# Block masks of seven heads divided between GpSimd and VectorE, with the order of steps planned anew

**Profile.** One profiled execution on the slowest core, in us unless ns is written; L12 is line 12 of the kernel. 1 busy time (PEld: TensorE's weight loads), 2 busy tenths in 40 slices (PEclk: granted clock), 3 DMA queues, 4 the chain that ended last, 5 costly groups with the idle time before them and its releaser, 6 DMA issues.

```text
span 1922.1 us, 53508 instructions; the slowest of 8 cores (1912.1 to 1922.1 us)
## 1 busy us (share of the span) xinstructions
PE 1820.9 (95%) x18408; PEld 1201.3 (63%) x18408; DVE 1282.7 (67%) x2659; ACT 1175.2 (61%) x2267; POOL 277.9 (14%) x298
## 2 busy tenths in 40 slices
PE   7458999999999999999999999999999999999999
PEld 2113455666676757585848586786886878754444
DVE  2696722568778787889788787667675556664333
ACT  3224438788888788889797756557566566630000
POOL 2101510111111111100010351111011002310000
PEclk9667999999999999999999999999999999999999
DMA  9999231313121312212131324334332214786554
GB/s 276 301 340 332 87 116 51 89 51 92 54 87 56 93 51 53 91 41 87 53 92 45 90 84 132 104 100 135 93 95 67 68 46 129 203 226 163 151 156 138
DMA packets 122152, 226.80 MB, mean 118 GB/s; under 512 B 11554, under 2 KB 69154, under 8 KB 116258
## 3 DMA queue, kind: packets, MB, share of 16 engines
q1 hardware_dynamic: 108452, 202.41, 35.5%
q10 hardware_dynamic: 13440, 20.98, 3.1%
HBM read 198.05 MB, written 25.30 MB: 116 GB/s over the span
## 4 chain that ended last, share of the span: by engine, by line
PE 81%; DMA 7%; DVE 6%; issue 3%; ACT 1%; SPq 1%; POOL 0%; DVEq 0%; ACTq 0%; POOLq 0%
PE ps L1478 23%; PE ps L1482 20%; PE ps L1459 12%; PE ps L1522 6%; PE ps L1498 6%; PE ps L1536 6%; DMA RP<-w_ada_t 4%; PE ps L1377 4%; PE ps L1549 2%; DMA stg<-w_in_s 2%; DVE BMX L1075 1%; PE ps L1488 1%; DMA M<-w_ada_g 1%; DVE M L1302 1%; PE ps L1427 1%
## 5 line engine op out<-in xcount | busy, mean ns | idle before, releaser
L1478 PE MATMUL ps<-W,hT 128*128 128x128 bf16 x8192 | 536.0, 219 | 0.7 <-DVE RP L1220 0.7
L1482 PE MATMUL ps<-hT,W 128*128 128x512 bf16 x2048 | 521.9, 380 | 1.7 <-DVE RP L1220 0.7
L959 ACT ACTIVATE P<-ps,small 128x512 bf16<-128x512 f32 (+3 forms) x640 | 388.1, 622 | 179.8 <-PE ps L1498 173.6
L1478 PEld LDWEIGHTS ps<-W,hT 128*128 128x128 bf16 x8192 | 481.1, 98 | 23.2 <-issue 8.4
L1269 DVE TENSOR_TENSOR P<-P,mask 128x512 bf16<-128x512 bf16 (+1 forms) x320 | 207.4, 663 | 169.0 <-ACT P L959 168.0
L734 POOL CAST W<-stg 128x1024 bf16<-128x1024 f32 x136 | 151.4, 1139 | 1055.7 <-PE ps L1482 502.6
L1302 DVE TENSOR_SCALAR_CACHE_REDUCE M<-RI,small 128x384 uint8<-128x384 f32 (+7 forms) x196 | 282.7, 1474 | 1.2 <-DVE small L1312 0.5
L1482 PEld LDWEIGHTS ps<-hT,W 128*128 128x128 bf16 x2048 | 184.3, 98 | 156.4 <-issue 10.9
L1522 PE MATMUL ps<-RP,P 128*128 128x129 bf16 x2176 | 225.5, 220 | 10.3 <-DVE yt L1282 4.2
L1005 ACT ACTIVATE RI<-ps 128x512 bf16<-128x512 f32 (+3 forms) x426 | 211.3, 531 | 37.0 <-PE ps L1536 35.9
L1498 PE MATMUL ps<-RP 128*128 128x128 bf16 x2176 | 221.3, 219 | 2.0 <-ACT RI L1005 0.6
(11 more groups left out here) (140 smaller groups left out, 1911.8 us busy)
## 6 DMA issues: line engine op xcount, KB each, us to landing
stg<-w_in_s SPq DMA_DIRECT2D x144, 512.0 KB, 5.1
RP<-w_ada_t SPq DMA_DIRECT2D x32, 1024.0 KB, 10.4
M<-w_ada_g SPq DMA_DIRECT2D x64, 256.0 KB, 3.5
BMX<-x SPq DMA_DIRECT2D x42, 256.0 KB, 4.6
out<-sd ACTq DMA_DIRECT2D x42, 256.0 KB, 4.8
RI<-xt SPq DMA_DIRECT2D x8, 1024.0 KB, 13.1
stg<-w_out SPq DMA_DIRECT2D x16, 512.0 KB, 6.1
M<-w_out SPq DMA_DIRECT2D x16, 512.0 KB, 7.0
```

What stands on the lines that cost most here:

```text
L959: e.activation(out=Pt[k % 4][:, 128 * b0:512], in_=PS[n % 3][:, 128 * b0:512], func=AF.Exp, bias=biasc[:, 16 * h + v:16 * h + v + 1], scal ...
L1478: ins = e.matmul(out=bank[:, qh * 128:(qh + 1) * 128], lhsT=hT[:, dh, tb * 128:(tb + 1) * 128], rhs=W[r][:, dh, :], start=(dh == 0), stop= ...
L1482: ins = e.matmul(out=bank, lhsT=W[r][:, dh, :], rhs=hT[:, dh, i * 512:(i + 1) * 512], start=(dh == 0), stop=(dh == 15))
```

**Starting point.**

- median of 3 runs: 1924.83 us (1922.68 to 2031.25)
- profiled execution, its own time: 1923.89 us
- span of its slowest core, which the profile shows: 1922.1 us
- PE busy: 1820.9 us (95%)
- DVE busy: 1282.7 us (67%)
- ACT busy: 1175.2 us (61%)
- POOL busy: 277.9 us (14%)
- chain that ended last: PE 81%, DMA 7%, DVE 6%, issue 3%, ACT 1%
- block masks on DVE, L1261: x252, 79.6 us, first and last start at 392.5 and 1063.2 us
- weight conversion on POOL, L734: x136, 151.4 us, mean 1139 ns
- mean granted clock of the cores: 0.972 to 0.976

**Computes.**

```python
# B = 8 sequences (one per core), L = 2048 tokens, 8 + 8 heads of 128
def _hybrid_layer(x, c, ...):
    shift, scale, gate = jnp.split(silu(c) @ w_ada + b_ada, 3, axis=-1)
    h = _rms_norm(x, g_norm) * (1.0 + scale[:, None, :]) + shift[:, None, :]
    qa, ka, va, za, q_idx, k_idx, w_idx, qb, kb, vb, zb = jnp.split(h @ w_in, COL_SPLITS, axis=-1)
    ... # RMS norm of q and k per head
    ya = _dsa_attention(...)   # top 256 keys of a query by an indexer's score, one choice for 8 heads
    yb = _moba_attention(qb, kb, vb, slopes)
    y = concat([ya * silu(za), yb * silu(zb)]) @ w_out
    return x + gate[:, None, :] * y

def _moba_attention(q, k, v, slopes):      # blocks of 256 tokens
    ... # own block: causal, ALiBi
    k_mean = jnp.mean(kb, axis=2)
    gate = jnp.einsum('bthd,bnhd->bthn', q, k_mean)
    gate = jnp.where(past[None, :, None, :], gate, NEG_INF)
    _, sel = lax.top_k(gate, 3)            # each query attends to three past blocks besides its own
    ... # one softmax over the own block and the three chosen
```

**Change tried.** In phases 1 to 7 a tile's block mask is multiplied by GpSimd where v is odd, and by VectorE where v is even; phase 8 stays with GpSimd alone. A tile with odd v takes up to two multiplications, one with even v takes one, since blocks are two tiles wide. TensorE and the reload of the table wait for whichever engine multiplied; both engines wait for the table at their first tile. The strings of phases 1 to 8 and, by a few letters, of phases 10 and 15 are new; the steps are the same ones, and a few are met in the neighbouring phase.

```diff
+def by_pool(p, v):
+
+    return p == 8 or v % 2 == 1
...
 NEXT = (          # one string of steps for each of 17 phases; phase 1 shown
     (
-     "CCHBLSLHHHLSLPCCCCLPPLLBHLLBSHSSALPLPPHLLSHBLLPHCCLLPHSCHBSAALLPHLLPBLHCCCHLSLHBSHLSPSABPHPCCLSHCLPPPHLHSLSHPCCH"
-     "LLPLCPHBLTHSASCCHLHLSPHCLLPHBLLSPHCCHLLSHCSAHLSTPHCCHLLSPCHGLPLLHCCCSLPHCLHPPHSSGGAPHCCCPLSLHHCHSLPLPPHLLBLPHLSH"
-     "SGAHBLSLHSHLLPLHBSLHPLLHSAPHBSHLLPHBLSLHLPLHLSLHPBAHSLHCCCPLBLHBCSPHPLHLLLPHCPSPTAABBPPB"),
+     "CCHBLSLHHHLSLPCCCCLPPLLBHLLBSHSSALPLPPHLLSHBLLPHCCLLPHSCHBSAALLPHLLPBLHCCCHLSLHBSHLSPSABPHPCCLSHCLPPPHLHSBLSHPCC"
+     "HLLPLCHBLPTHSABSCCHCLHLSPHBLLPHLLSHCCPHLLSHCBSAHLSHBCCPLHCGLSPHLLSPHCCCLLSHBPHCHPLSPGGASHCCCLLPPHCSHHBLLPLPPLHLL"
+     "BSHSGABHSHLPLHSLHLPLHSLHPLLHSAPHSHLLPHLSLHLPLHLSLHPAHSLHCCCPLLHSPHCPLHLLLPHCSTPPAATBBBPP"),
...
@@ sync engine: before the block table is loaded anew @@
                         if p >= 2:
-                            e.wait_ge(*v_pm.at(p - 2, 39))
+                            e.wait_ge(*v_pm.at(p - 2, 38))
+                            e.wait_ge(*p_gate.at(p - 2, 39))
@@ pool @@
-                    elif s[0] == "S" and p == 8 and past_parts(*TILES[s[1]][:2]):
+                    elif s[0] == "S" and p <= 8 and past_parts(*TILES[s[1]][:2]) and by_pool(p, TILES[s[1]][1]):
...
-                        if j >= 2 and v == 1:
+                        if j >= 2 and v <= 2:
                             e.wait_ge(*d_mr[j].at(p - 1))
@@ dve @@
-                    elif s[0] == "S" and p <= 7 and past_parts(*TILES[s[1]][:2]):
+                    elif s[0] == "S" and p <= 8 and past_parts(*TILES[s[1]][:2]) and not by_pool(p, TILES[s[1]][1]):
...
-                        if j >= 2 and v == 1:
+                        if j >= 2 and v <= 2:
                             e.wait_ge(*d_mr[j].at(p - 1))
@@ pe: before PV of a tile with a block mask @@
                         elif past_parts(j, v):
-                            e.wait_ge(*(v_pm if p < 8 else p_gate).at(a, k))
+                            e.wait_ge(*(p_gate if by_pool(p, v) else v_pm).at(a, k))
```

More of the change, by code:

```diff
@@ L204 @@
     (
-     "CCHBLSLHHHLSLPCCCCLPPLLBHLLBSHSSALPLPPHLLSHBLLPHCCLLPHSCHBSAALLPHLLPBLHCCCHLSLHBSHLSPSABPHPCCLSHCLPPPHLHSLSHPCCH"
-     "LLPLCPHBLTHSASCCHLHLSPHCLLPHBLLSPHCCHLLSHCSAHLSTPHCCHLLSPCHGLPLLHCCCSLPHCLHPPHSSGGAPHCCCPLSLHHCHSLPLPPHLLBLPHLSH"
-     "SGAHBLSLHSHLLPLHBSLHPLLHSAPHBSHLLPHBLSLHLPLHLSLHPBAHSLHCCCPLBLHBCSPHPLHLLLPHCPSPTAABBPPB"),
-    (
-     "HCBLHCSHLHCSLLPCCBPPLLHLCHBSLHSSLPABSPHPLSLHCCHLSPLPCHBLPLHLLSBHCCAACLPHLSHBLPLHSLSBPHCCHLLSHCBLHSATPCCPPPHCSLSH"
-     "HLPLBLPPLHLSLHCCPHLSACHSHLSLHCCPHLLSHCLPHLLSPPHCCLHACHGSSPLHLCCSHCLBPLHCHSHLCCBLLHCLHBHCGAGTTLHLHPPSPPSLHLHLLGPB"
-     "PPPSSLHSHLSPAHBSLHLPLHSLPHBLLSHLPHBLSAHPHBLSLHLPLHLLLPHLCCCSAHSLPHCPHLLLPHPLCLLPSTAABBPBP"),
@@ L212 @@
-    (
-     "CHCBLHSHLHSLSCPCCCPLPLPLBHBLSHSLSHLPPHSBASCCHCLPLHSBHLLPLHSLHBCCPLHCLSPHBSAPHALSHCCPLHLSCHLHBLLTHPCCPSPHCLSHPLHA"
-     "LBTCCHPSPSLPCHLPHBLLLPHLSHCCLPHSCAHSLHBLSHCCPLCHLSGPHLLSPHCCCCLLSHPPHPPPHSGGALHLCCCBSLPHLPCHHLLBHSLSPHLSAHLSHLBP"
-     "LHSLHLPLHBSLHPLGHSAPHLBSHLPHLLSHLPHBLSLHBLPHSAHPCCCLLLHPPHCLPLLHLLTPHSCSALLPLLLPLPLTBAATBB"),
-    (
-     "BHCCLHSHLHCSLSPBCCPLPHLLCPHBLSHSLSPPHLHBSCCPACLSHLPHBLLSHLPLHBCCPLHCLSHSABSPHLLPPLHCCCLPLPHPLHLHBLSSAHCCCLHLPLHL"
-     "BLPLHLLSHCCAACLHLLPHBLSHLSHCCLHLSPPCHLSALSPHLLBLPHCCCPLHGLLHSLHCCCSSASHHCPLHSLBPLHCCCSLHLCHHLBHLLGHGALLTPPPHPSSH"
-     "LLHLPSPSPSPHLLBSPHLSAHLPLHSLPHBLLSHLPHLSLHPGAHBSHLPHLSLHCCCPBLHBCLSPHPHLLSPHCTPPAAPPTBBB"),
@@ L220 @@
-    (
-     "BHCCLHSHLHSLSCPCCPPLCLBPLHBLHSSLHSLPPHSBASCCHCLPLHSHBLLPLHSLHBCCPLHCLSPHSABPHLLSHCCPLHLLHCBLHSLLHHCCALLHLCHBLLLH"
-     "HCCLLHTPCPPPHSSAALHCCPSPPLPCHLHSLLPHBLSPLHCCCHGLSSAPLHLSHCCCLSHLPCHPPLHBLLLHCCCSHSCSAHLHBLLHLLHLLLHBGHGATTLPPPHS"
-     "SHLPGHLLLHBLLHPSPSPSPASTHPSPSPLHSLLPHBLSHLLPLHLSLHPBAHSLHCCCPLLHBSPHCPLHLBLLPPHCSPBAABBPP"),
-    (
-     "HCCBLHSHLHSLSPLCPPCCLPLCTBHBLSHSLSHLPPHSBASCCHCLPLHSBHLLPLHSLHBCCPLHCLSPHSBAPHLSHCCLPPCHLLPPPHLSLHBLPLHCCCSAHSLP"
-     "HLBLSHLLPHCCLPLHLCPHBASHALSHCCLHSLCPHLPLHBLLSHCCPLHSCAGHSSPLHCCCLSHCLPHHBLSLHCCCLLHLBHHCGAGTTLHPPSPSHLLPHLLGHBLH"
-     "PSPSPSPLHLSHPSALHBLPLHSLPHLLBSHLPHLSAHPHBLBSLHLPLHLLLPHLCCCSAHSLPCHPHLLLPPHLCLLPSTAABPPBB"),
@@ L228 @@
-    (
-     "BHCCLHHSLHSLSCPCCPPCLLPBLHBLHSSLHSLBPHSAPSCCHCLLHLBHPSLPLHSLBHCCPLCHLSPHBSAPHLSHBCCPLHCLSHLHLBLTHCCCHPPSPLSHPLHA"
-     "LTCCHLPSPCSPHLPLHBLLSHLPHCCLPHSCAHSLHBLSHCCPLCHLSGPHLLSPHCCCCLLSHPPHPPPHSGGALHLCCCBSLPHLPCHHLLBHSLSPHLSAHLSHLBPL"
-     "HSLHLPLHBSLHPLGHSAPHLBSHLPHLLSHLPHBLSLHBLPHSAHPCCCLLLHPPHCLPLLHLLTPHSCSALLPLLLPLPLTBATBB"),
-    (
-     "BHCCSHSHSCHSPBSCCPHPHSCPHBSHPPSHCCHHCPSPBHSHCCPHSPHCBSPHSHCCPPCHSHPBSHPHPSCCHTHHCBPSPSHCCPHSHCPBHSHCCPHSHCPBHSHC"
-     "CPHSPHCBSPHSCCHCPPHSHCPSBHPSCCHCPTHCHHPSPBSHPHSHBPHSHPHSBHPHSPHSBHPHSHPHBSHPHSHBPCCCBHSPHCSPHPHPPCPTBPBB"),
+     "CCHBLSLHHHLSLPCCCCLPPLLBHLLBSHSSALPLPPHLLSHBLLPHCCLLPHSCHBSAALLPHLLPBLHCCCHLSLHBSHLSPSABPHPCCLSHCLPPPHLHSBLSHPCC"
@@ new lines @@
+     "HLLPLCHBLPTHSABSCCHCLHLSPHBLLPHLLSHCCPHLLSHCBSAHLSHBCCPLHCGLSPHLLSPHCCCLLSHBPHCHPLSPGGASHCCCLLPPHCSHHBLLPLPPLHLL"
+     "BSHSGABHSHLPLHSLHLPLHSLHPLLHSAPHSHLLPHLSLHLPLHLSLHPAHSLHCCCPLLHSPHCPLHLLLPHCSTPPAATBBBPP"),
+    (
+     "CHCBLSHLHHSLCLPCCPPCLLBLHBSHLSSPHBLSALPPSHLLHBCCHCSLLPPHBLLPLHSAAHBCCLSHCLPHLBPLHSLSPHBCCHCLLSHBLHSATPCCPPPHCSLS"
+     "HHBLPLLPPLHBLSLHCCPHLSACHBSHLSHBCCPLCHLLPHBLSHLLPHBCCLPCHGSAHSSPLHCCCLSHBCLPHBHLSHCCCLLHLHCHLGHGALLTPPPPHSHSLLHP"
+     "SPSPLHLSLPPHLSGAHSLHLPLHSLPHLLSHLPHLSAHPHLSLHLPLHLLLPHLCCCSAHSLPCHPHLLLHLCLPLSTPPAATBBPBP"),
@@ new lines @@
+    (
+     "CBHCLHSHLHSLSCPCCCPLPLPLBHBLSHSLSHLPPHSBASCCHCLPLHSBHLLPLHSLHBCCPLHCLSPHBSAPHALSHCCPLHLSCHBLHLLTPPPPHCCCHSLSHBPL"
+     "PASHLSLHBCCPHCLLSHLPHBLLSHCCPHLSCAHPLHBLSHCCCPLHLSGPHLLSPHCCCLLSHBPHHCSGGALHLCCCLTPPPPHCSHHSPLBPHLLLPHLSPGAHBLSH"
+     "LSHLSHBLLPLHSLHBPLTBAHSPHLSHLPHLLSHLPHLSLHLPHSAHPCCCLLLHPPHCLPPLLHLLTHSCSALLPLLLLLBBAAPBP"),
+    (
+     "HCCBLHSHLHSLSPLCPCCPLPLCTBHLBSHSLSHLPPHSABSCCHCLPLHSHBLLPLHSLHBCCPLHCLSPHABSPHLLPPLHCCLPLPPHCLHLLHBSSSAHCCHLLPHC"
+     "LPLBLPHLLLHCCSAALHLCHBLHLLSPHCCLHLLPCHBSSALHSLLHBPCCPLHCLLHSGLPLHCCCSSASPHCHLHBSLPLHCCCSLHBLHHCLLHLGABLTTHGLLHPP"
+     "SPSLHPLHLGLHPBSPSPSPASTHLHBPBSLPLHSLPHLLSHLPHLSLHPAHSHLPHLSLHCCCPLHLSPHCPHLLSPPHCPBAABPBP"),
@@ new lines @@
+    (
+     "HCBLHCSHLHSLSPLCPCCCLLPPTBHLSHBSLSHLPPHSABSCCHLCPLHSHBLLPLHSLHBCCPLHCLSPHSABPHLLSHCCPPCLHLLPPPHLLHBLSSAHCCLPHLLP"
+     "CHBLLLPHLLSHBCCASHLLCHAPLHSLLBPHCCHCLSLPHLHBSSACCPCHGLLSHHLSLPPHLCCLBSPHCLHCHLSHCCCBSGACLHGHLLHBLLHLGHLLTPPPPHSS"
+     "ATHBPSPSPSHLPLSHLBLPLBHSLHPLLHSAPHSHLLPHLSLHLPLHLSLHPAHSLHCCCPLLHSPHCPLHLLLPHCPSPTAABBBPP"),
+    (
+     "CCHLBSHLHSHLSPLPLLCCCCSTPPBLHSLHBSLHSAHBPSHPCCLHCLLHPBSLPLHSLHCCPLHLSCPHBSAPHLSHBCCLPHCLLHPSLPPPLHLSHCCLPAHCSLPB"
+     "LHLSHLLPLHBCCLPHCLSHAASHLSHBCCLPHCLLPHLBSHLLPHCCLPHSACGHSSPLHCCCLSHBLPHCHLSHCCCBLLHLCHHLBGHALLGTHLHPPSPSPLHLHLLG"
+     "HBPSPSPSPASLHBPSLHLPLHSLPHBLBLSHLPHLSAHPHLSLHLPLHLLLPHLCCCSAHSLPHCPHLLLHLCLPLSTPPAATBBPBP"),
@@ new lines @@
+    (
+     "HCCBLHHSLHSLSPCCCCPLLPPLBHLBSHSLSHLPPHSABSCCHCLPLHSHBLLPLHSLHBCCPLHCLSPHSABPHLSHCCPLHLSCHBLHLLTPPPHPCCCHSLSHPBLP"
+     "ASHLSLHBCCPHLCLSHLPHBLLSHCCPHLSACHPLHBLSHCCCPLHGLSPHLLSPHCCCLLSHBPHCHSGGALHLCCCLBTHLHCPPPHPSHSLLHLPSPLPSABHLSHLP"
+     "LHSLBHLPLHSLHPBLGHSABPHLSHLPHLLSHLPHLSLHLPHSAHPCCCLLLHPPHCLPLHLLLHSCSALLLLLLLTPPTAPBPBB"),
+    (
+     "BHCCHSHSSHSTCPSBPPCCPPSCSPSHHBHHHPCCHSHCBPHSHCCPHSPHCBSPHSHCCPPCHSHBPSHPHPSCCHTHCHBPSPSHCCPHSHCBPHSHCCPHSHCBPHSH"
+     "CCPHSPHCBSPHSCCCHPPCHSHBPSHPCCCSHCPTHHHHBPSPSPHSHBPHSHPHBSHPHSPHBSHPHSHPHBSHPHSBHBPCCCHSPHCSPHPHPPCPPTBBB"),
@@ L238 @@
     (
-     "CCHMSSHCSHSHMPSHCCPPCHMSPHSHPPSHMCCCTHPSHPHMSHCCPHSCPMHSPHSHMCCCPHPSHPSHMPPHSCCHCTHMPSPHSHCCPMCHSHPHMSHCCPHSCHMP"
-     "HSHCCPHMSCPHSPHSCCCHMPPHCSHPSMHPCCCPSHTHCHMPSPHSHPHSHPHSHPHSHPHSPHSHPHSHPHSHPHSHPCCCHSCPHSPHPPHPCPPTM"),
+     "CCHMSSHCSHSHMPSHCCPPCHMSPHSHPPSHMCCCTHPSHPHMSHCCPHSCPMHSPHSHMCCPPHCSHPSHMPPHSCCHTHMCPSPHSHCCPMHSCHPHMSHCCPHSCHMP"
+     "HSHCCPHMSCPHSPHSCCCHMPPHCSHPSMHPPSCCCHTHHCMPSPHSHPHSHPHSHPHSHPHSPHSHPHSHPHSHPHSHPCCCHSCPHSPHPPHPCPTMP"),
     (
@@ L253 @@
     (
-     "CCHSSHCSHSHPSPSHCCTPCPSHPPSHTHHHCCPSPSPPHCSHSPSHPPSHPSHPPSHTCCCHPSPHCSHPHSPHCCSHCPSHPHSPHCCSPHCSPHSHPPSHPSHPPSHT"
+     "CCHSSHCSHSHPSPSHCCTPCPSHPPSHTHHHCCPSPSPPHCSHSTPSHPPSHPSHPPSHHCCCPSPCHSHPHSPHCCSHCPSHPHSPHCCSPHCSPHSHPPSHPSHPPSHT"
      "HPCCCSPHCSHPSHPHSHCCPSHCPHSPHSHCCPHSCPHSHPSHPHSPHSPPPHPCPPTT"),
```

**Effect.** About level: a run takes 0.2% more time than it did.

The kernel takes 1929.44 us (median; before, on the same chips, 1924.94). The ratio to the kernel before is 1.002 with a 95% interval of 1.0013 to 1.0028: under 2%, but clearly slower, by some 4 us. Each median is over 18 executions, of which four of either kernel took 1999 us and more, and the ratio leaves these out.

The account below looks back on a forecast made before the run. TensorE was taken to bound the kernel here. Up to 1.7 us of mask waits gone, some 2 us from freer VectorE and new order, less about 1 us for late odd tiles: 3 us faster, 1922 us, range 1911 to 1932.

Parts of the forecast that it names:

- What bounds the stretch: Phases 1 to 7, while VectorE multiplies block masks: TensorE busy 658.63 of 672 us, so better feeding could return at most 13.4 us.
- 1.7 us of waits for masks: TensorE's waits for VectorE's block masks within the 672 us, of which up to all 1.7 us would go.
- What moves: Odd-diagonal multiplications of seven phases cost GpSimd 109 us together, leaving it at about 183 of 672 us and VectorE near 495.
- The late masks, 1 us: Odd tiles masked on GpSimd come after 1.4 us in place of 0.64 us; about 1 us lost, other matmuls standing between.
- Some 2 us more from a freer VectorE and the new order: Phases with the moved masks and new strings: a gain of some 2 us beyond the mask waits gone.
- The other side: GpSimd's latency holds the four P slots, stalling TensorE 0.75 us per odd tile, 74 us at most; 1935 us, no own chance.

**Why the prediction was wrong.**

**What bounds the stretch.** The prediction took it that TensorE is fed nearly without a gap in phases 1 to 7 and that little can be won. That held. With the odd masks left out altogether, on no engine, the old order took 782.2 us from TensorE's first projection of phase 1 to its first of phase 9, against 784.8 before: 2.6 us was all there was to win from freeing VectorE of them. The prediction had 1.7 us of waits for masks and took them as gone. They did not go: on one core TensorE waited 2.0 us for masks before, and after the change 1.4 us for VectorE's and 1.1 us for GpSimd's.

**What moves.** It put 109 us of multiplications onto GpSimd and saw GpSimd far from full. GpSimd's busy time rose by 106.1 us (277.9 to 384.0), its 256-column multiplication took 697 ns. That held too, and says nothing yet of the time. VectorE it put near 495 us over the 672 us from 392 us on; it was 508.6. The subtraction took mean durations off busy time, which counts overlapping instructions once: with the 168 multiplications left out, on no engine, VectorE's busy time fell by only 33.0 us (1281.0 to 1248.0 on one core), and with them on GpSimd, in the same order, by 24.4 us (to 1256.6). The sum also forgot VectorE's 28 multiplications of 128 columns.

**The late masks, 1 us.** It charged some 1 us for odd masks that come late from GpSimd, since other matmuls stand between the scores and their use. For the kernel as changed the number was nearly right: in the new order the masks on GpSimd cost 789.6 - 788.2 = 1.4 us. That was luck as far as the reason goes, since the order that hides them was not priced. In the old order they cost 788.8 - 782.2 = 6.6 us. The prediction saw that a mask can stand behind a weight conversion and gave it no price. That was nearly half of it: with the last conversion of six of the seven phases made after the last mask, the old order took 785.8 us, 3.0 less.

**The new order, where the prediction failed.** "Some 2 us more from a freer VectorE and the new order" took the new order as neutral or a gain, with nothing to rest on, since no row can price an order that has not run. This step failed, and the new order is the main cause of the loss in the kernel as changed: with no odd mask on any engine, the new strings took 788.2 us and the old ones 782.2, 6.0 us more. That is already 3.4 us over the 784.8 of the kernel before, so even masks that cost nothing could not have made the new order faster. By these times the 4.8 us are +6.0 for the order, +1.4 for masks on GpSimd, and less the 2.6 us that the same masks had cost on VectorE. Phase 8 points the same way without an experiment: GpSimd made its masks in both kernels, and it went from 77.3 to 78.4 us.

**Read the other way round.** The two parts don't add up, so the split depends on the order in which they are made. The engine alone, with the old strings, gave 788.8 us (+4.0), the strings on top 789.6 (+0.8): by this reading the late masks are the larger part, and the new strings didn't win them back. The new order takes the cost of GpSimd's masks from 6.6 to 1.4 us, and pays 6.0 for it. It can't be kept with the masks on VectorE either: that took 804.3 us, 19.5 over before, with TensorE waiting for VectorE's masks, normalizations and outputs.

**The other side.** The prediction's case for slower, GpSimd's lateness holding the four P slots, gave 1935 us. The lateness is real (+4.0 us with the old order), against the 10 us that the forecast gave it. In the kernel as changed it is the 1.4 us of above, less than the 2.6 that the same masks had cost on VectorE. What the traces name are TensorE's own waits for late masks (5.5 us on one core with the old order), nearly half of the cost through the conversions ahead of them; what held slots add was not measured.

**What stays open.** Why the new order is 6.0 us longer. Halving the columns of VectorE's counting passes (about 100 us of its work) or of ScalarE's rectified logits (about 80 us), in both orders, left 5.2 us of the 6.0 each time, so the length of neither explains it. TensorE's gaps of 0.2 us and more grew by the whole 6 us, from 24 to 27 us in the old order to 31 in the new, while it switches between kinds of matmuls slightly less often (1707 times against 1719). Of the 6.0 us, 3.5 are named as waits that ScalarE ended (9.2 us against 5.7), about a third each on the norms' logarithms and on the copies of the threshold masks. Which steps of the new order bring them about isn't shown.

**What to carry to other kernels.**

When work moves to an idle engine, look at what stands ahead of it in that engine's queue before you look at the length of the moved instruction: a mask of 0.4 us behind a conversion of 2 to 2.5 us cost TensorE, which bounds the kernel, up to 1.5 us, and 3.0 us in all, though the engine was busy for only a fifth of the span. When a change also plans the order anew, run the order without the work that it was planned for: here that one run showed a price of 6.0 us, of which the waits named in the profile of one core held about half (14.7 us against 11.4). Run each part of the change with the other put back as well: here the parts interact so strongly that neither has a price of its own. And where whole runs scatter by several us, time a fixed piece of work between two marks in the trace; over the 8 cores of an execution it repeated within about 1.5 us in the kernel before, the kernel after and four of the five variants that differ in the order or in the odd masks.

**What the runs showed of the hardware.**

Some of VectorE's instructions wait for GpSimd's. The even masks (128x512) took 420 ns in the mean before, 422 ns with the odd masks left out, and 470 ns (old order) and 479 to 494 ns (new order) with the odd masks on GpSimd. The lines of core 1, with the old order, odd masks on GpSimd and then left out:

```profile
L1267 DVE TENSOR_TENSOR P<-P,BMX 128x512 bf16<-128x512 bf16 x70 | 32.9, 470 | 45.8 <-ACT P L965 45.6
```

```profile
L1266 DVE TENSOR_TENSOR P<-P,BMX 128x512 bf16<-128x512 bf16 x70 | 29.5, 422 | 47.1 <-ACT P L964 46.9
```

The mean hides what happens. With the old order and the odd masks on GpSimd, 61 of the 70 took 427 ns or less on every core, and nine took 0.53 to 1.30 us. Each of the nine ended 0.27 to 0.28 us after an instruction of GpSimd did: six times a weight conversion, three times a mask. The longest, on core 1:

```profile
649.09 2.15 POOL L740 CAST W<-stg 128x1024 bf16<-128x1024 f32 x2
650.22 1.30 DVE L1267 TENSOR_TENSOR P<-P,BMX 128x512 bf16<-128x512 bf16 x1 [0.85 <-ACT P L965]
```

The conversions end at 651.24 us and the mask at 651.52. Over the 0.42 us of the others the six that met a conversion took 3.0 us more together, the three that met a moved multiplication 0.4 us. So most of the rise in this mean comes from conversions that the masks now meet. The kernel before has such meetings too: on core 1 four of VectorE's masks of 256 columns took 1.12 us there, where the median is 0.29 us, and each ended 0.14 to 0.15 us after a conversion did.

Over all of VectorE's instructions, its busy time on core 2 was 1281.0 us before, 1248.0 us with the odd masks left out and 1256.6 us with them on GpSimd, in the same order: moving them gave 24.4 of the 33.0 us. The Trainium skill, "SBUF — State Buffer", section "SBUF: two separate sides", says that a VectorE instruction with two SBUF inputs and a GpSimd instruction that reads SBUF exclude each other from a shared pair of ports for the whole of the instruction. The trace agrees with it as far as the even masks go, which have two such inputs: the nine that took longer ended only after GpSimd's instruction had.
